# Short convolution with its two projections in chunks of seven half-products

### What does this kernel compute?

```python
def shortconv_mixer(h, w_in, conv_w, w_out):
    gb, gc, u = jnp.split(h @ w_in, 3, axis=-1)      # w_in: 1024 x 3072
    return (gb * dw_conv(gc * u, conv_w)) @ w_out    # 3 taps along the tokens; w_out: 1024 x 1024
```

### Which lines change?

Input projection, output projection and their evacuation are rewritten in the feed-forward's way. 12 chunks for the input (in each group of three: kind 0 is gc, kind 1 is u, kind 2 is gb) and 4 for the output. The loads stay the same. The multiplications, the convolution and the gate now take the halves of a tile as they come. VectorE's order in a chunk: first sum, weight sums of the next chunk, second and third sum, multiplications; after a chunk of kind 1 the convolution of two tiles (six operations, each settled), ahead of the next chunk's first sum. In the output projection VectorE adds each of seven parts into x as it is made; there are no copies by ScalarE. The first weight sums of the following stage are made after the last addition of squares. The diff, cut to its core:

```diff
@@ TensorE
+            def out_projection_of_chunks(job, sums):
...
+                for pair in range(KT // 2):
+                    begins = pair == 0
...
+                    if begins:
+                        pe.wait_ge(S["og_ready"], n.take("og_ready", 4))
+                    part(c.banks[0], c.a11, b11, 4, True, slot_begins=True)
+                    pe.wait_ge(S["weights_summed"], n.take("weights_summed"))
+                    if begins:
+                        pe.wait_ge(S["moving_summed"], t0 + 1)
+                    part(c.banks[1], s1, t1, 4, True)
+                    if begins:
+                        pe.wait_ge(S["og_ready"], n.take("og_ready", 4))
+                    part(c.banks[2], c.a12, b21, 4, True)
+                    pe.wait_ge(S["snap_read"], c.snapped(2))
+                    part(c.banks[1], s4, b22, 4, False)
+                    if begins:
+                        pe.wait_ge(S["moving_summed"], t0 + 3)
+                    part(c.banks[0], s2, t2, 4, False)
+                    pe.wait_ge(S["snap_read"], c.snapped(3))
+                    part(c.banks[0], s3, t3, 4, False)
+                    if begins:
+                        pe.wait_ge(S["moving_summed"], t0 + 4)
+                    pe.wait_ge(S["sum_read"], c.summed(3))
+                    part(c.banks[0], c.a22, t4, 4, False)
...
+                result_squares(job, frees_slot=True)
@@ TensorE, end of ffn
-                result_squares(job)
+                result_squares(job, frees_slot=job is not None)
@@ TensorE
             def short_convolution():
-                for i in range(12):
-                    pair_of_tiles(fresh=(i == 0))
...
+                first, second = chunk(0), chunk(1)
+                for bank in (0, 1):
+                    evacuated_last(bank)
+                first_parts(first, slot_begins=False, fresh=h0)
+                first_parts(second, slot_begins=False)
+                other_parts(first, moving_ready=t0 + 3)
+                other_parts(second, slot_begins=True)
+                for c in range(2, SC_CHUNKS):
...
+                    following = chunk(c)
+                    first_parts(following)
+                    other_parts(following)
@@ ScalarE, short_convolution
+                for c in range(SC_CHUNKS):
...
+                    for snap, (part, bank) in enumerate(((p1, r1), (p6, r1), (p5, r2))):
+                        act.wait_ge(S["part_done"], begun + part)
+                        nc.scalar.activation(snaps[c % 2][snap], bank, ACT.Copy).then_inc(S["snap_read"], n.give("snap_read"))
@@ VectorE, end of ffn
+                if job == 6:
+                    first_weights_of("sc")
+
+            def add_chunks_of_projection(job):
...
+                    steps = ((0, early, r1, "snap_read"), (1, late, r2, "snap_read"), (0, early, r3, "sum_read"),
+                             (0, late, r2, "sum_read"), (0, late, r1, "snap_read"), (1, late, r1, "sum_read"),
+                             (1, early, r1, "sum_read"))
+                    for step, (q, half, bank, told) in enumerate(steps):
+                        dve.wait_ge(S["part_done"], n.take("part_done"))
...
+                        nc.vector.scalar_tensor_tensor(xq, bank, scales[q], xq, ALU.mult, ALU.add
+                                                       ).then_inc(S[told], n.give(told))
...
+                        if pair < KT // 2 - 1 and step in (4, 5):
+                            sum_weights((pair + 1) % 2, 4, (0, 1) if step == 4 else (2, 3))
+                add_square(KT - 2)
@@ VectorE, short_convolution
+                for which, k in ((1, 4), (3, 8), (2, 8), (4, 8)):
+                    dve.wait_ge(S["h_ready"], h_at - KT + k)
+                    sum_moving(halves, sc_moving, which)
+                sum_weights(1, 4)
...
+                for c in range(SC_CHUNKS):
+                    g, kind = c // 3, c % 3
...
+                    if c == SC_CHUNKS - 1:
+                        dve.wait_ge(S["og_ready"], n.now("og_ready"))
+                        sum_moving(projected, sc_out_moving, 1)
...
+                    nc.vector.tensor_tensor(put[0][:, early], r3, snap[0], ALU.add).then_inc(S["sum_read"], n.give("sum_read"))
+                    if c:
+                        sum_weights((c + 1) % 2, 4)
+                    dve.wait_ge(S["part_done"], begun + p7)
+                    dve.wait_ge(S["snap_read"], snapped + 3 * c + 3)
+                    nc.vector.tensor_tensor(put[1][:, late], r1, snap[2], ALU.add).then_inc(S["sum_read"], n.give("sum_read"))
+                    dve.wait_ge(S["part_done"], begun + p3)
+                    nc.vector.tensor_tensor(put[0][:, late], r2, snap[1], ALU.add).then_inc(S["sum_read"], n.give("sum_read"))
...
+                    if kind == 1:
+                        settle(nc.vector.tensor_tensor(put[0], put[0], factor[:, 0, :], ALU.mult))
...
+                    dve.wait_ge(S["part_done"], begun + p4)
...
+                    nc.vector.tensor_tensor(put[1][:, early], r1, factor[:, 1, early], ALU.mult
+                                            ).then_inc(S["sum_read"], n.give("sum_read"))
+                    last = nc.vector.tensor_tensor(put[1][:, late], put[1][:, late], factor[:, 1, late], ALU.mult)
...
+                    for i in range(2):
...
+                        settle(convolve(sc_sum[:, i, :], sc_pad[:, i, :], T, taps))
...
+                for which in (3, 2, 4):
+                    sum_moving(projected, sc_out_moving, which)
@@ VectorE, block2_vector
-                add_result(7, lambda: first_weights_of(None))
+                add_chunks_of_projection(7)
+                first_weights_of(None)
```

More of the change, by code:

```diff
@@ L481, in build @@
         sc_sum = view(2060, 2, T)
+        sc_moving = [view(4096 + 1024 * i, 4, HALF) for i in range(4)]
+        sc_out_moving = [view(8192 + 1024 * i, 4, HALF) for i in range(4)]
+        SC_CHUNKS = 12
         block = ctx.enter_context(nc.Block())
```

116 lines of the change are left out of this document (91 added, 25 removed).

### Where does the old version spend its time?

The page is one execution under the profiler, slowest core; times in us unless marked ns, Lnnn a source line. Parts: engine busy times, 40 slices in busy tenths (PEclk is TensorE's granted clock), DMA queues, the critical chain, the costliest instruction groups (busy, mean ns, idle before and its releaser), DMA issues.

```text
span 2842.5 us, 32196 instructions
## 1 busy us (share of the span) xinstructions
PE 2699.3 (95%) x11791; PEld 1768.6 (62%) x11791; DVE 1314.0 (46%) x2667; ACT 659.5 (23%) x1575; POOL 1069.4 (38%) x574
## 2 busy tenths in 40 slices
PE   6799999998999999899998899899999999999997
PEld 5356544465666544465645565788887444888886
DVE  7133367334556643333555663443554322433554
ACT  2133123322333432232214522111101001111101
POOL 4785188048583005850683002870001880000000
PEclk7899999999999999999999999999999999999999
DMA  7342343145342114332441003452223542222222
GB/s 244 106 129 92 95 131 115 59 117 147 83 126 53 30 45 124 115 94 59 120 140 38 1 16 99 147 153 89 85 82 99 164 148 74 74 89 85 83 88 71
DMA packets 245112, 277.81 MB, mean 98 GB/s; under 512 B 41427, under 2 KB 217824, under 8 KB 244864
## 3 DMA queue, kind: packets, MB, share of 16 engines
q1 hardware_dynamic: 216000, 175.03, 20.3%
q0 software_dynamic: 28224, 100.86, 11.5%
q10 hardware_dynamic: 768, 0.30, 0.0%
HBM read 274.06 MB, written 2.10 MB: 97 GB/s over the span
## 4 chain that ended last, share of the span: by engine, by line
PE 86%; DVE 4%; DMA 3%; ACT 2%; issue 2%; POOL 1%; SPq 1%; DVEq 0%; ACTq 0%; POOLq 0%
PE psum L1588 27%; PE psum L727 20%; PE psum L921 12%; PE psum L1101 7%; PE psum L895 3%; PE psum L1267 2%; PE psum L782 2%; PE psum L1285 1%; PE psum L907 1%; PE psum L1060 1%; PE psum L1061 1%; PE psum L1419 1%; PE psum L1123 1%; DMA ring<-in_ffn_w_gate 1%; POOL ada_ring L669 1%
## 5 line engine op out<-in xcount | busy, mean ns | idle before, releaser
L657 POOL DMA_DIRECT2D ada_ring<-in_ada_w x192 | 114.8, 598 | 1251.9 <-DVEq L2401 803.6
L727 PE MATMUL psum<-h,ring 128*128 128x512 f32 (+1 forms) x1280 | 538.9, 580 | 16.2 <-DVE arena L2345 4.7
L669 POOL TENSOR_SCALAR ada_ring<-ada_ring,cond 128x1024 f32<-128x1024 f32 x168 | 479.7, 2856 | 8.4 <-POOL ada_sum L673 2.1
L727 PEld LDWEIGHTS psum<-h,ring 128*128 128x128 f32 x1280 | 243.1, 192 | 295.4 <-issue 277.0
L673 POOL TENSOR_TENSOR ada_sum<-ada_sum,ada_ring 128x1024 f32<-128x1024 f32 x168 | 396.9, 2363 | 14.9
L921 PE MATMUL psum<-og,ring 128*128 128x512 f32 x768 | 334.9, 595 | 0.3
L1588 PE MATMUL psum<-og,arena 128*128 128x256 f32 x1152 | 258.6, 379 | 1.7 <-ACT probs L2225 1.7
L921 PEld LDWEIGHTS psum<-og,ring 128*128 128x128 f32 x768 | 145.2, 191 | 180.1 <-issue 180.1
L1588 PEld LDWEIGHTS psum<-og,arena 128*128 128x128 f32 x1152 | 218.7, 190 | 32.1 <-issue 2.4
L1101 PE MATMUL psum<-h,ring 128*128 128x512 f32 x496 | 229.4, 593 | 1.4 <-DVE arena L2473 1.4
L1819 ACT ACTIVATE probsT<-psum 128x128 f32<-128x128 f32 (+3 forms) x232 | 104.5, 451 | 338.9 <-PE psum L895 338.4
(11 more groups left out here) (387 smaller groups left out, 3818.0 us busy)
## 6 DMA issues: line engine op xcount, KB each, us to landing
ada_ring<-in_ada_w POOLq DMA_DIRECT2D x192, 512.0 KB, 4.1
ring<-in_ffn_w_gate SPq DMA_DIRECT2D x22, 1024.0 KB, 5.3
ring<-in_ffn_w_up SPq DMA_DIRECT2D x22, 1024.0 KB, 5.4
ring<-in_ffn_w_down SPq DMA_DIRECT2D x16, 1024.0 KB, 5.2
ring<-in_sc_w_in SPq DMA_DIRECT2D x12, 1024.0 KB, 5.8
ring<-in_mla_w_in SPq DMA_DIRECT2D x10, 1024.0 KB, 5.5
ring<-in_mla_w_out SPq DMA_DIRECT2D x8, 1024.0 KB, 5.1
ring<-in_swa_w_in SPq DMA_DIRECT2D x16, 512.0 KB, 5.5
```

Source lines behind the costliest of these rows:

```text
L657: pool.dma_start(ada_ring[:, i % 2, :], w[k * P:(k + 1) * P, first(part)]).then_inc(arrived[i % 2], n.give(f"ada_in{i % 2}", 16))
L669: step = nc.gpsimd.tensor_scalar(piece, ada_ring[:, i % 2, :], c, None, ALU.mult)
L727: m = pe.matmul(tile.at[:, part], lhs(k), rhs(k), start=(k == 0), stop=(k == K - 1))
```

### How long did it take before?

| | us |
|---|---|
| median of the runs | 2848.48 |
| the profiled execution's own time | 2844.35 |
| its span on the core | 2842.5 |
| TensorE busy | 2699.3 (95%) |
| VectorE busy | 1314.0 (46%) |
| GpSimd (POOL) busy | 1069.4 (38%) |
| share of TensorE in the chain that ended last | 86% |

### What happened to the run time?

The edit hardly moved the run time (+0.42%).

| | before | after |
|---|---|---|
| median of 8 runs each, us | 2849.3 (2845.95 to 2856.15) | 2861.11 (2855.85 to 2873.17) |
| the profiled execution's own time | 2844.35 | 2856.45 |
| its span | 2842.5 | 2854.6 |
| first feed-forward, first matmul to the first one of the squares behind it | 424.0 | 422.9 |
| from there to the first input matmul | 7.4 | 8.8 |

The ratio is 1.0042, 95% interval 1.0028 to 1.0057: 8 to 16 us slower. The predicted time was 2867.

What follows compares the result with a forecast made beforehand. The prediction took TensorE's own work to bound both stages before the change. Input stage +19.4, output projection -1.8 and the wait behind it +1.3 gave +18.9 us on the median 2848.48: 2867 us, range 2853 to 2879.

Steps and rivals of the forecast that it cites:

- TensorE's own work: Input and output projection: sixteen chunks of 12.06 us, 193.0 us against 219.9, so -26.9 us.
- Start of the input stage: First two chunks of the input stage, with waits for h tiles and the third slot: 33 us, ends 31 and 37.
- Ordinary chunks: Input chunks of kind 0 and 1, weight sums held by POOL: five at 13.28 us, one about 12.5, together 78.9.
- Chunks of kind 2: Input chunks 2, 5, 8: seventh product waits 6.1 us for VectorE's queue, slow clock adds 1.7; 19.9 us each, 59.6 together.
- Rival 1: Input stage: POOL's holds stay as in earlier rows, 16.0 us per chunk of kind 2; total +7.3 us, 2856; 21%.
- just covered, and by 0.3 us only: Chunks of kind 2 without POOL: sum allows the seventh product at 10.0 us, TensorE reaches it at 10.3, no wait.
- Chunk 11: Input chunk after POOL has ended: one more 128x1024 sum in front, a wait of 0.9 us, 13.0 us in all.
- Output projection: Four chunks of 48.2 us, plus 4.0 for exposed bank reads and 0.8 in the first: 53.0 against 54.8, -1.8 us.
- Behind it: After the output projection: TensorE waits 1.27 us for the last addition of squares, +1.3 us; following weight sums cost nothing.
- 2 (VectorE keeps up): Input stage: POOL's steps fall beside the sums, ten chunks about 12.3 us, start 31; 154 us, total 2837; 5%.
- 3 (the change cancels): Input stage: start 31, ordinary chunks 12.7, kind 2 14.5 us; 164 us, total about 2848; 7%.
- 4 (a hold through both of POOL's instructions): Input stage: POOL holds VectorE through both instructions, kind 2 chunks 43 us, ordinary 20; total +133, 2981; 2%.

Runs made afterwards that it cites:

- e5_out_order: Changed kernel with the output projection's products in the feed-forward's order, without ScalarE copies: median 2855.36 us, 1.0031 of the kernel before; output projection 49.6 us.
- e6_gates: Changed kernel with the short convolution's gate column read after tile 1 of h instead of tile 3: one run, input stage 184.6 us.
- e1_new_no_pool: Changed kernel without POOL's multiplications and additions beside the short convolution, loads kept: median 2839.27 us, 0.9965 of the kernel before; input stage 152.1 us.
- e4_no_conv: Changed kernel with the three-tap convolution left out: one run, input stage 166.2 us.

### Why was the prediction right, step by step?

The direction, the stage and the mechanism of its long chunks were right; the time was 5.9 us too high, within the range. The stages differ in the two profiled executions by 1.4 + 13.7 + 1.3 + 1.2 = +17.6 us, where +18.9 was predicted. That the two sums are so near is luck in part: the input stage was put 5.7 us too high (184.5 against 178.8), and 3.1 us too little for the output projection and 1.4 us that were not seen at all made up for most of it. The first feed-forward and what lies before it fell 5.7 us shorter in the execution after, and with +0.2 behind the second one the sum is the 12.1 us between the two spans. No run tells whether those 5.7 us are more than scatter: the beginning of the first feed-forward lay between 1748.6 and 1757.2 us in the profiled executions.

- **TensorE's own work, -26.9 us.** Right: a chunk without waits was 12.09 us long, predicted 12.06, and sixteen of them are 193.4 us.
- **Start of the input stage, 33 us.** 30.5 in the profile after (2180.25 to 2210.72), and 30.7 in e5_out_order, 32.0 in e6_gates; a little under the lower end of 31 twice. The reason given, a third slot that lands late and whose weight sums stand ahead of the sum, is what the trace shows (5.95 us of idle time on VectorE, then 3.97 on TensorE).
- **Ordinary chunks, 78.9 us.** 79.4 measured, in six chunks of 12.1 to 14.5. The number was right, the reason only half: the prediction put the excess down to POOL's hold on the weight sums, but VectorE also waits for the slot there, 5.3 us in chunk 3, where nothing is held. That wait stood in the rows, 31.8 us ahead of the weight sums, and wasn't used; the rate taken from the feed-forward's loads had it inside, and so the sum came out.
- **Chunks of kind 2, 19.9 us each.** 19.67, 17.69 and 19.41: 56.8 us against 59.6. The three executions with this input stage give 18.8 on the mean of nine (17.7 to 19.7). Rival 1's 16.0 us were in none of the nine. e1_new_no_pool and e4_no_conv confirm both halves of the reason, POOL and the convolution. The term that was mis-sized is not the hold but the queue without it. In chunk 8 of e1_new_no_pool the weight sums are done and the second sum could begin 8.2 us into the chunk, the seventh product 8.7, where the prediction had 10.0 (it reckoned 2.43 us for a convolved tile, measured 2.09). With POOL the seventh product began at 16.1, 14.2 and 15.8 us, on the mean 6.7 us later; in the nine chunks the mean is 6.6, and 6.4 was taken. So "just covered, and by 0.3 us only" was too tight: undisturbed the cover was about 1.7 us, and the 0.67 us of wait in chunk 2 of e1_new_no_pool is a late slot's. The waits were 4.9 us on the mean instead of 6.1. For the clock behind them 1.7 us was taken; it cost 1.8 us in the chunk itself and, behind two of the three, 0.3 and 0.9 us in the next one.
- **Chunk 11, 13.0 us.** 12.1, no wait, for the same reason: its queue is shorter than was reckoned. POOL ended at 2341.8, 5 us ahead of this chunk.
- **Output projection, -1.8 us.** This is the step that failed: it was +1.3. "Some 0.5 each with the semaphores" measured 0.58 us of idle and, from start to start, 0.85 (2.57 against 1.72). The rest of it is on TensorE: where nothing waits a product begins 0.17 us ahead of the end of the one before (1.89 us busy, 1.72 apart), and behind a wait it is busy for 1.99. The 0.05 us that the prediction takes off stands in no row. So the reads cost 6.8 us in four chunks, not 4.0; the 0.8 us more for the first chunk were right. e5_out_order shows that the projection could have had -5.2, near the -5.8 named for hidden reads.
- **Behind it, +1.3 us**, and the weight sums at nothing. Both right: the wait is 1.27 us, and the reciprocal waits for ScalarE's root, not for the sums.
- **Missed: 1.4 us ahead of the stage.** The seven products wait until the banks are known to be free, and with that for the gate column that VectorE reads after the fourth tile of h; the plain product had no such wait. (The profile names ScalarE's h for this wait, but the first matmul moves with the read in e6_gates.) By that one profile it isn't to be had back by moving the read.
- **Rivals.** 2 (VectorE keeps up) needed chunks of kind 2 under 13.6 us, which exist only without POOL's arithmetic or in another order; without the convolution they took 13.8 to 14.9. 3 (the change cancels) needed ordinary chunks of 12.7 and chunks of kind 2 of 14.5; they were 13.2 and 18.9 on the mean. 4 (a hold through both of POOL's instructions) would have made chunks of 43; the longest was 19.7. The Trainium skill's rule (SBUF — State Buffer, Who interferes with whom), that such instructions exclude each other for their whole length, is borne out in POOL's TENSOR_TENSOR (it held VectorE's 2.72 and 2.46 us operations above to its end) but not in its TENSOR_SCALAR, in whose second half L2938 took its undisturbed 0.75 us (2219.32) and, before, L3026 0.68.

### What carries over to other kernels?

Fewer columns on TensorE are paid for on the engine that makes the sums; before such a trade, write down the queue of that engine for one period and find what TensorE waits for in it: put that first and cut the long work into pieces on both sides. Here this turned +0.4% into -0.3% with as many VectorE instructions as in the changed kernel (2807). Ask of each piece of that queue also whether it waits for a load: what stands behind it waits too. Work that is put off comes due at the end of the stage, so look at the next stage before you count the gain, and let a product that continues a bank never follow the one that wrote it.

### What did the runs show of the hardware that was not expected?

- **What POOL's TENSOR_SCALAR holds depends on when its partner begins.** Two-input VectorE operations are held for about the first microsecond (L3314, 1.32 us for 256 columns that take 0.42). VectorE's own TENSOR_SCALAR, the first operation of a convolved tile (128x512, 0.48 us undisturbed), behaves otherwise. In the eight profiles that have POOL's arithmetic and the convolution, the 11 that began together with POOL's took 1.33 to 1.42 us. Of the 16 that began 1.4 to 2.2 us into it, eight took 1.42 to 1.73 us and ended 0.3 us behind it, as L2937 at 2212.69 above, and eight took their usual 0.47 to 0.49. What decides between these two isn't shown. The 13 that began in the first 0.33 us of POOL's TENSOR_TENSOR all ended 0.3 us behind it.
- **The clock behind a wait.** Behind the 15 waits of 3.6 to 5.6 us in the input stages of all profiles with the new code the seventh product's matmuls are busy for 3.0 to 3.8 us instead of 1.99, and the product behind them is slow too in most: from start to start both together lose 1.7 to 3.1 us, 2.3 on the mean. Behind shorter waits it varies: 3.28 us busy behind a wait of 2.00 in e1_new_no_pool, 2.69 behind 1.88 in e4_no_conv, but 1.99 behind 1.89 in the profile after. The 1.7 us of the prediction, taken from a wait of 2.10, is the lower end for the long ones.
- **The same code, other chunks.** With POOL beside it the untouched feed-forward had chunks of 12.1 to 17.6 us in the profiled executions and the same input stage took 178.8, 179.2 and 184.6 (the last with one small read moved). A comparison of such stages needs several executions, or the experiment that takes the partner away.
